# Filter taps on TensorE, gated products and projections written out and merged, and the experts' rows cleared in front of the differential attention

## The chip, the cores and the metric

One core of a Trainium2 chip runs the whole program. The metric is the device time of one execution in microseconds (us). Of the kernel before there are three timed runs, with a median of 5686.62 us (5684.95 to 5691.09), and one profiled execution. TensorE is PE in the profile (PEld are its weight loads), VectorE is DVE, ScalarE is ACT, GpSimd is POOL and SyncE is SP, which issues most transfers.

## The reference, cut to what matters

The program is two pairs of transformer layers in float32, on 512 latent tokens and 256 context tokens with 1024 channels. The first pair is a gated delta-rule mixer and a grouped-query attention. The second pair is a layer that mixes an mLSTM with a differential attention, followed by a SwiGLU feed-forward, and a layer with a gated convolution, followed by a mixture of eight experts. These are the lines that the change bears on:

```python
# projections: p = u @ w_in, split by columns (q, k, v, z of the attention; q, k, v, o of the mLSTM)
p = jax.nn.softmax(s1, axis=-1) - lam * jax.nn.softmax(s2, axis=-1)     # differential attention
y = (jax.nn.silu(u @ w1) * (u @ w3)) @ w2                               # SwiGLU, 2816 inner columns
a, g = jnp.split(u @ pw1_w + pw1_b, 2, axis=-1)                         # convolution layer
h = a * jax.nn.sigmoid(g)
h = depthwise_conv(h, dw_w) + dw_b                                      # 31 taps, each channel by itself
h = jax.nn.silu(layernorm(h, ln_g, ln_b))
y = h @ pw2_w + pw2_b
# experts: slot_tok and slot_g start as zeros; rows that no token fills stay zero
```

## The kernel before

Activations lie with 128 channels on the partitions and tokens along the free dimension, so a [1024, 512] array is 8 tiles of 128x512. Every stage is a block of its own with one instruction stream for each engine and its own semaphores; the five engines meet at the end of a block before any of them begins the next. There is no planner: the order of the work is written out by hand, stage after stage, in `program` and `second_block`.

`linear` (L395) computes one projection. SP loads one 128-column weight tile for each slot of a ring of `unroll` slots; TensorE multiplies it with all tokens, one matmul for each of the 8 contraction tiles and each span of tokens (256 context and 512 latent, or 512 latent alone); VectorE or ScalarE takes the result out of PSUM. TensorE and the others run in loops (`Fori`) of `unroll` tiles, and at the head of a round TensorE waits until all tiles of the rounds before have been taken:

```python
pe.wait_ge(w_ready[s], r * 16 + 16)
pe.wait_ge(taken, r * unroll)
```

The attention's projections are three such blocks (`att_kv`, `att_q`, `att_z`), those of the mLSTM four (`mq`, `mk`, `mv`, `mo`). Each begins with its own weight loads.

`gated_up` (L2149) does a pair of tiles at a time: 2 x 8 matmuls of 128x512 into two PSUM banks, an activation on the first by ScalarE (L2334 for the feed-forward, L2346 for the convolution), and the product with the second by VectorE (L2335, L2347). Two pairs make a round, with the same wait for `taken` at its head. The feed-forward has 22 pairs. For the convolution layer (8 pairs, 4 rounds) `depthwise` (L2205) is called in VectorE's stream at the end of each round: 31 taps for each of the two tiles, one pass over 512 columns each (L2219 the first tap, L2222 the others), alternating between the two tiles. VectorE does not take the next pair before these taps are done, and TensorE's next round waits for that.

Between the two, `zero_edges` (L2365) clears 15 columns on each side of `padded` and a 128x1024 tile `zeros`, and SP writes this tile to all the experts' rows in device memory: 16 blocks of `moe_rows_in` and 15 of `moe_rows_out`, 512 KB each (L2385). GpSimd waits for these writes when it scatters tokens to the experts, some 400 us later. The weights of the convolution's first pairs are next in SP's order (L2167).

The differential attention is `attend` (L1388), fully written out: 16 units of scores, exponentials, transposes and products; it issues no transfer. `token_major` stands before it and `head_norm` behind it.

Of the kernel before, what the change touches and what calls it, by code (L numbers as in the profile page):

```python
# [54 lines left out]
def spans_of(n):  # L55

    return [(0, CTX), (CTX, LAT)] if n == TOK else [(0, LAT)]
# [337 lines left out]
def linear(k, name, w, src, kt_n, nt, spans, evacuate, unroll=2, on="vector", extra=None):  # L395
# [6 lines left out]
    with ExitStack() as c:  # L402
# [35 lines left out]
        block.vector(take) if on == "vector" else block.scalar(take)  # L438

# [1119 lines left out]
def mlstm_project(k, u, raw_q, raw_k, mv, mo):  # L1559
# [589 lines left out]
def gated_up(k, name, w, src, n_pairs, take_first, take_second, then=None):  # L2149

    nc = k.nc
    U = 2
    with ExitStack() as c:
# [6 lines left out]
        rounds = n_pairs // U  # L2162

        @block.sync
        def _(sp):
            for s in range(U):
                sp.dma_start(ring[:, s, :, :], w[s]).then_inc(w_ready[s], 16)  # L2167
            with sp.Fori(1, rounds) as r:
                for s in range(U):
                    sp.wait_ge(pair_done, r * U + (s + 1 - U))  # L2170
                    sp.dma_start(ring[:, s, :, :], w[r * U + s]).then_inc(w_ready[s], 16)

        @block.tensor
        def _(pe):
            with pe.Fori(0, rounds) as r:
                for s in range(U):
                    pe.wait_ge(w_ready[s], r * 16 + 16)
                    pe.wait_ge(taken, r * U)
                    for half in range(2):
                        for kt in range(KT):  # L2180
                            last = nc.tensor.matmul(k.ps[:, 2 * s + half, :], ring[:, s, half, kt * P:(kt + 1) * P], src(kt),  # L2181
                                                    start=(kt == 0), stop=(kt == KT - 1))
                    last.then_inc(pair_done, 1)

        @block.scalar
        def _(act):
            with act.Fori(0, rounds) as r:
                for s in range(U):
                    act.wait_ge(pair_done, r * U + (s + 1))
                    act.wait_ge(taken, r * U)  # L2190
                    take_first(r * U + s, act_out[:, s, :], k.ps[:, 2 * s, :]).then_inc(first_taken, 1)

        @block.vector
        def _(dve):
            with dve.Fori(0, rounds) as r:
                for s in range(U):
                    dve.wait_ge(first_taken, r * U + (s + 1))
                    take_second(r * U + s, act_out[:, s, :], k.ps[:, 2 * s + 1, :]).then_inc(taken, 1)
                if then is not None:
                    dve.wait_ge(taken, r * U + U)  # L2200
                    then(dve, r)
            dve.wait_ge(taken, n_pairs)


def depthwise(k, padded, y, tap):  # L2205


    nc = k.nc

    def convolve(dve, r):  # L2210
        for j in range(CONV_W):
            for i in range(2):
                if j:
                    dve.wait_ge(tap[i], r * CONV_W + j)
                out = y[:, bass.ds(r * 2 + i, 1), :].rearrange("p a n -> p (a n)")
                src = padded[:, bass.ds(r * 2 + i, 1), j:j + LAT].rearrange("p a n -> p (a n)")
                w = k.vec("dw_taps")[:, bass.ds(r * (2 * CONV_W) + (i * CONV_W + j), 1)]
                if j == 0:
                    nc.vector.tensor_scalar(out, src, w, k.vec("l1_conv_dw_b")[:, bass.ds(r * 2 + i, 1)], ALU.mult,  # L2219
                                            ALU.add).then_inc(tap[i], 1)  # L2220
                else:
                    nc.vector.scalar_tensor_tensor(out, src, w, out, ALU.mult, ALU.add).then_inc(tap[i], 1)  # L2222
    return convolve
# [52 lines left out]
def second_block(k, x):  # L2276
# [4 lines left out]
    with ExitStack() as c:  # L2281
# [30 lines left out]
        with ExitStack() as c1:  # L2312
# [15 lines left out]
    c_moe = ExitStack()  # L2328
    zeros = sb(c_moe, "zeros", [P, D])
# [9 lines left out]
    with ExitStack() as c:  # L2339
        u, padded, y = k.u[:, :, 0:LAT], sb(c, "padded", [P, KT, LAT + CONV_W - 1]), sb(c, "y4", [P, KT, LAT])  # L2340
        norm_modulate(k, "n4", x, u, LAT, k.vec("l1_mix_pre_g"), [(0, LAT, mod(104, 2), mod(96, 2))])
        zero_edges(k, padded, zeros)
        edge = CONV_W // 2
        bias = k.vec("l1_conv_pw1_b")
        gated_up(k, "pw1", k.io["pw1"], lambda kt: u[:, kt, :], KT,
                 lambda t, tmp, ps: nc.scalar.activation(tmp, ps, ACT.Sigmoid, bias=bias[:, bass.ds(t + KT, 1)]),  # L2346
# [15 lines left out]
    c_moe.close()  # L2362


def zero_edges(k, padded, zeros):  # L2365


    nc = k.nc
# [684 lines left out]
```

## Time and profile before

| | us |
|---|---|
| median of three timed runs | 5686.62 |
| the profiled execution's own time | 5692.4 |
| its span on the core | 5690.8 |
| TensorE busy | 4744.4 (83%) |
| VectorE busy | 1636.6 (29%) |
| ScalarE busy | 1026.9 (18%) |
| GpSimd busy | 195.1 (3%) |

The span runs from the first to the last instruction of the core; 1.6 us of the profiled time lie outside it. Busy time is a sum over instructions. A float32 matmul shows as two MATMUL and two LDWEIGHTS records. The ends of TensorE's records are modelled, so a record overlaps the next one a little. "Idle before" is the time in which an engine had nothing running, and what it names is what ended that time.

### The profile page before, as it was taken

To read this page: it belongs to the slowest core of one execution; us is meant where nothing else is said; L and a number is where in the kernel's file an instruction comes from. 1 tells how busy PE (TensorE), PEld (TensorE's weight loads), DVE (VectorE), ACT (ScalarE), POOL (GpSimd) and SP (SyncE) were. 2 spreads that over 40 slices of the span, in tenths; PEclk is the share of its full clock that TensorE was granted. 3 is DMA by queue.
4 is the path that set the end of the run, shared out by engine and by line. 5 is a ranking of instruction groups with operands and counts; after the bars stand their busy time and mean duration, and the time that the engine had idled before them with its cause. 6 is when DMAs were issued, how large, how long until landed. Compare 5 with 4: busy or idle time off the path is not lost. (4 is left out here: it accounts for less than half of the span.)

```text
span 5690.8 us, 78492 instructions
## 1 busy us (share of the span) xinstructions
PE 4744.4 (83%) x32970; PEld 3211.1 (56%) x32970; DVE 1636.6 (29%) x3498; ACT 1026.9 (18%) x1749; POOL 195.1 (3%) x333
## 2 busy tenths in 40 slices
PE   6789999999977897867867899664599999999996
PEld 2356766676675444434543344222277777777775
DVE  0245565555551104322553100256200000000001
ACT  1223333333321104211122100101100000000001
POOL 0000010010110000000000000000000000000000
PEclk8799999999988998978988999877699999999998
DMA  9400000000001110011100122130277777777774
GB/s 412 176 27 17 26 26 22 20 26 26 9 30 52 37 67 5 30 38 41 33 5 30 66 74 93 54 130 22 84 301 293 281 286 281 273 284 293 276 293 161
DMA packets 86560, 668.09 MB, mean 117 GB/s; under 512 B 8800, under 2 KB 12128, under 8 KB 41568
## 3 DMA queue, kind: packets, MB, share of 16 engines
q1 hardware_dynamic: 80336, 641.80, 29.4%
q0 software_dynamic: 5904, 21.50, 1.0%
q8 instruction: 266, 4.36, 0.3%
q14 instruction: 54, 0.44, 0.0%
HBM read 630.49 MB, written 32.77 MB: 117 GB/s over the span
## 5 line engine op out<-in xcount | busy, mean ns | idle before, releaser
L2693 PEld LDWEIGHTS ps<-mr_xg,mr_up_ring 128*128 128x128 f32 x8448 | 991.8, 196 | 138.4 <-issue 138.4
L2693 PE MATMUL ps<-mr_xg,mr_up_ring 128*128 128x128 f32 x8448 | 995.4, 280 | 70.7 <-issue 69.4
L666 PE MATMUL ps<-u,dn_ring 128*128 128x256 f32 (+1 forms) x1536 | 588.6, 513 | 46.4 <-ACT dn_eg L939 39.3
L2747 DVE TENSOR_TENSOR mr_hidden<-mr_act,ps 128x256 f32<-128x256 f32 x144 | 57.4, 399 | 1482.1 <-ACT mr_act L2728 1482.1
L2705 PE MATMUL ps<-mr_down_ring,mr_hidden 128*128 128x512 f32 x1056 | 477.0, 592 | 0.0
L666 PEld LDWEIGHTS ps<-u,dn_ring 128*128 128x128 f32 x1536 | 274.4, 194 | 186.2 <-issue 102.0
L2181 PE MATMUL ps<-arena,ffn_ring 128*128 128x512 f32 x704 | 307.5, 598 | 29.1 <-DVE hidden L2335 15.2
L2728 ACT ACTIVATE mr_act<-ps 128x256 f32<-128x256 f32 x144 | 52.6, 366 | 1380.6 <-PE ps L2693 1380.6
L2705 PEld LDWEIGHTS ps<-mr_down_ring,mr_hidden 128*128 128x128 f32 x1056 | 189.6, 191 | 183.6 <-issue 183.6
L774 PE MATMUL ps<-dn_y,dn_xx 64*64 64x64 f32 x3840 | 241.2, 224 | 37.4 <-ACT dn_y L1009 37.1
L2181 PEld LDWEIGHTS ps<-arena,ffn_ring 128*128 128x128 f32 x704 | 133.8, 191 | 202.8 <-issue 179.4
L774 PEld LDWEIGHTS ps<-dn_y,dn_xx 64*64 64x64 f32 x3840 | 195.6, 137 | 90.5 <-ACT dn_y L1009 90.5
L1228 DVE TENSOR_TENSOR dn_xx<-dn_xx,ps 128x512 f32<-128x512 f32 x240 | 164.2, 684 | 282.1 <-PE ps L777 275.7
L777 PE MATMUL ps<-dn_xx,dn_y 64*64 64x64 f32 x3840 | 236.0, 221 | 0.0
L777 PEld LDWEIGHTS ps<-dn_xx,dn_y 64*64 64x64 f32 x3840 | 196.5, 138 | 0.0
L427 PE MATMUL ps<-arena,dn_out_ring 128*128 128x256 f32 (+1 forms) x512 | 167.9, 490 | 28.3 <-DMA dn_out_ring<-dn_w_out 23.9
L2181 PE MATMUL ps<-arena,pw_ring 128*128 128x512 f32 x256 | 120.0, 632 | 82.2 <-DMA pw_ring<-pw 55.4
L427 PE MATMUL ps<-hidden,ffn_d_ring 128*128 128x512 f32 x352 | 154.0, 600 | 9.5 <-DMA ffn_d_ring<-ffn_down 8.6
L2222 DVE SCALAR_TENSOR_TENSOR y<-padded,small,y x240 | 159.4, 746 | 0.0
L758 PEld LDWEIGHTS ps<-dn_xx,dn_mt 64*64 64x64 f32 x3840 | 123.0, 135 | 59.0 <-issue 26.0
L427 PEld LDWEIGHTS ps<-arena,dn_out_ring 128*128 128x128 f32 x512 | 97.9, 192 | 98.6 <-issue 84.9
L1009 ACT ACTIVATE dn_y<-ps 128x256 f32<-128x256 f32 x288 | 103.2, 382 | 262.7 <-PE ps L758 218.9
(513 smaller groups left out, 5549.4 us busy)
## 6 DMA issues: line engine op xcount, KB each, us to landing
mr_up_ring<-moe_up SPq DMA_DIRECT2D x120, 2048.0 KB, 8.5
mr_down_ring<-moe_down SPq DMA_DIRECT2D x120, 1024.0 KB, 7.9
mod_ring<-mod_w SPq DMA_DIRECT2D x36, 2048.0 KB, 11.5
dn_ring<-dn_w SPq DMA_DIRECT2D x48, 512.0 KB, 3.5
mr_up_ring<-moe_up_narrow SPq DMA_DIRECT2D x24, 1024.0 KB, 4.8
ffn_ring<-ffn_up SPq DMA_DIRECT2D x22, 1024.0 KB, 4.7
mr_down_ring<-moe_down_narrow SPq DMA_DIRECT2D x24, 512.0 KB, 3.4
ffn_d_ring<-ffn_down SPq DMA_DIRECT2D x8, 1408.0 KB, 6.7
```

What stands on the lines that cost most here:

```text
L427: last = nc.tensor.matmul(k.ps[:, s * len(spans) + b, 0:n], ring[:, s, kt * P:(kt + 1) * P], src(kt, t0, n), start=(kt == 0), stop=(kt == ...
L666: done = nc.tensor.matmul(k.ps[:, bank + b, 0:n], ring[:, i % RING, kt * P:(kt + 1) * P], u[:, kt, t0:t0 + n], start=(kt == 0), stop=(kt = ...
L758: last = nc.tensor.matmul(k.ps[half, a, col:col + H], mt[half, level % 2, n, :], xx[half, n, 0, :], start=True, stop=True)
L774: nc.tensor.matmul(k.ps[half, 2 + a, col:col + H], xx[half, n, 1, :], y[half, n, :], start=True, stop=True)
L777: last = nc.tensor.matmul(k.ps[half, 2 + a, col + H:col + P], y[half, n, :], xx[half, n, 1, :], start=True, stop=True)
L1009: nc.scalar.activation(y[:, 4 * a:4 * a + 4, :].rearrange("p n t -> p (n t)"), k.ps[:, a, 0:4 * H], ACT.Copy).then_inc(y_ready, 1)
L1228: nc.vector.tensor_tensor(both, both, k.ps[:, 2 + a, :].rearrange("p (n x) -> p n x", n=4), ALU.subtract).then_inc(xx_ready, 1)
L2181: last = nc.tensor.matmul(k.ps[:, 2 * s + half, :], ring[:, s, half, kt * P:(kt + 1) * P], src(kt), start=(kt == 0), stop=(kt == KT - 1))
L2222: nc.vector.scalar_tensor_tensor(out, src, w, out, ALU.mult, ALU.add).then_inc(tap[i], 1)
L2693: last = nc.tensor.matmul(k.ps[:, ch % 2, (m * width + f) * P:(m * width + f + 1) * P], up_ring[:, ch % UR, at * P:(at + 1) * P], xg[:, kt ...
L2705: last = nc.tensor.matmul(k.ps[:, 4 + half, :], hidden[:, ch % 2, f * P:(f + 1) * P], down_ring[:, ch % DR, f * D + half * BANK:f * D + (h ...
L2747: nc.vector.tensor_tensor(hidden[:, ch % 2, 0:n], act_out[:, ch % 2, 0:n], k.ps[:, ch % 2, n:2 * n], ALU.mult).then_inc(h_ready, 1)
```

## The change

- A new function `linears` runs several projections in one block. A ring of four weight slots and four pairs of PSUM banks is shared by all tiles of all projections, every instruction is written out without loops, and TensorE waits for the tile four back instead of for a whole round. The attention's three and the mLSTM's four projections become one call each.
- `gated_up` is written out without loops, and its PSUM banks go from two pairs to four, so TensorE waits for the pair four back. Its weight ring stays at two slots. The feed-forward alone uses it now.
- `gated_convolution` takes the place of `gated_up` with `depthwise` in the convolution layer. Of the 31 taps of each tile, TensorE does the last 8 (16 for the last pair of tiles): one matmul for a tap, with a diagonal matrix of that tap's weights as the stationary operand and the shifted input as the moving one, summed in PSUM banks 4 to 7. ScalarE makes the diagonal matrices by scaling the identity. VectorE does the remaining 23 (15) taps and then adds TensorE's sum. On TensorE the taps of a pair of tiles stand behind the projection of the next pair.
- The clearing of the experts' rows becomes `clear_rows` and stands between `token_major` and `attend` of the differential attention, and a new empty block `rows_are_clear` behind `attend` waits for the writes to land. `zero_edges` keeps the two small memsets.

```diff
+def linears(k, name, src, kt_n, jobs):
...
+    S = 4
...
+            for g, w, t, _, _, _ in steps:
+                if g >= S:
+                    sp.wait_ge(tile_done, g + 1 - S)
+                sp.dma_start(ring[:, g % S, :], w[t]).then_inc(w_ready[g % S], 16)
...
+            for g, _, _, spans, _, _ in steps:
+                pe.wait_ge(w_ready[g % S], 16 * (g // S + 1))
+                if g >= S:
+                    pe.wait_ge(free[g % S], g // S)
+                for kt in range(kt_n):
+                    for b, (t0, n) in enumerate(spans):
+                        last = nc.tensor.matmul(k.ps[:, 2 * (g % S) + b, 0:n], ring[:, g % S, kt * P:(kt + 1) * P],
+                                                src(kt, t0, n), start=(kt == 0), stop=(kt == kt_n - 1))
+                last.then_inc(tile_done, 1)
...
-    linear(k, "mq", k.io["l0_w_mq"], src, KT, PAIRS, lat, take_q)
-    linear(k, "mk", k.io["l0_w_mk"], src, KT, PAIRS, spans_of(TOK), take_k)
-    linear(k, "mv", k.io["l0_w_mv"], src, KT, PAIRS, spans_of(TOK), take_tile(k, "vector", mv))
-    linear(k, "mo", k.io["l0_w_mo"], src, KT, PAIRS, lat, take_tile(k, "scalar", mo, ACT.Sigmoid), on="scalar")
+    linears(k, "mlstm", src, KT, [
+        (k.io["l0_w_mq"], PAIRS, lat, take_q, "vector"),
...
+    U, BANKS = 2, 4
...
+            for t in range(n_pairs):
+                pe.wait_ge(w_ready[t % U], 16 * (t // U + 1))
+                if t >= BANKS:
+                    pe.wait_ge(taken, t + 1 - BANKS)
+                for half in range(2):
+                    for kt in range(KT):
+                        last = nc.tensor.matmul(k.ps[:, 2 * (t % BANKS) + half, :], ring[:, t % U, half, kt * P:(kt + 1) * P],
+                                                src(kt), start=(kt == 0), stop=(kt == KT - 1))
+                last.then_inc(pair_done, 1)
...
+def gated_convolution(k, w, src, bias, padded, y):
...
+    by_pe = [8] * (pairs - 1) + [16]
...
+        added = lambda p: sum(CONV_W - by_pe[q] + 1 for q in range(p + 1))
...
+            for t in range(KT):
+                if t >= 2:
+                    sp.wait_ge(projected, t - 1)
+                sp.dma_start(ring[:, t % 2, :, :], w[t]).then_inc(w_ready[t % 2], 16)
...
+            def project(p):
+                for t in (2 * p, 2 * p + 1):
+                    pe.wait_ge(w_ready[t % 2], 16 * (p + 1))
+                    if p:
+                        pe.wait_ge(gated, t - 1)
...
+            def filter_(p):
+                n = by_pe[p]
+                for t in (2 * p, 2 * p + 1):
+                    pe.wait_ge(diag_ready, t + 1)
+                    pe.wait_ge(gated, t + 1)
+                    if p > 1:
+                        pe.wait_ge(tap[t % 2], added(p - 2))
+                    for i in range(n):
+                        j = CONV_W - n + i
+                        last = nc.tensor.matmul(k.ps[:, 4 + t % 4, :], diag[:, t % 2, i, :], padded[:, t, j:j + LAT],
+                                                start=(i == 0), stop=(i == n - 1))
+                    last.then_inc(filtered, 1)
...
+            project(0)
+            for p in range(1, pairs):
+                project(p)
+                filter_(p - 1)
+            filter_(pairs - 1)
...
+                for t in (2 * p, 2 * p + 1):
+                    if p:
+                        act.wait_ge(filtered, t - 1)
+                    for i in range(n):
+                        at = t * CONV_W + CONV_W - n + i
+                        last = nc.scalar.activation(diag[:, t % 2, i, :], k.ident, ACT.Copy, scale=taps[:, at:at + 1])
+                    last.then_inc(diag_ready, 1)
...
+            def add(p):
+                for t in (2 * p, 2 * p + 1):
+                    dve.wait_ge(filtered, t + 1)
+                    dve.wait_ge(tap[t % 2], added(p) - 1)
+                    nc.vector.tensor_tensor(y[:, t, :], y[:, t, :], k.ps[:, 4 + t % 4, :], ALU.add).then_inc(tap[t % 2], 1)
...
+            def sum_taps(p):
...
+                for j in range(CONV_W - by_pe[p]):
...
+            gate(0)
+            sum_taps(0)
+            for p in range(1, pairs):
+                gate(p)
+                add(p - 1)
+                sum_taps(p)
+            add(pairs - 1)
...
+            zeros = sb(c1, "zeros", [P, D])
+            clear_rows(k, zeros)
             attend(k, "diff", dq, dk, vtok, od, 1, 4, False, 2, float(HW) ** -0.5, weights=weight[:, :])
+            rows_are_clear(k)
             head_norm(k, "dn2", od, 4, mix[:, 4:8, :], k.vec("diff_norm_g"), k.con("ln_rest"))
...
-        zero_edges(k, padded, zeros)
...
+        zero_edges(k, padded)
+        gated_convolution(k, k.io["pw1"], lambda kt: u[:, kt, :], k.vec("l1_conv_pw1_b"), padded, y)
...
-            nc.vector.memset(padded[:, :, 0:edge], 0.0)
-            nc.vector.memset(padded[:, :, edge + LAT:LAT + 2 * edge], 0.0)
             nc.vector.memset(zeros[:, :], 0.0).then_inc(zeroed, 1)
-            dve.wait_ge(zeroed, 1)
...
             for rows, n in ((k.moe_in, BLOCKS + 1), (k.moe_out, BLOCKS)):
                 sp.dma_start(rows.rearrange("(b p) d -> p b d", p=P),
                              zeros[:, :].unsqueeze(1).broadcast_to([P, n, D])).then_inc(k.rows_cleared, 16)
+def rows_are_clear(k):
...
+            sp.wait_ge(k.rows_cleared, 32)
...
+                    linears(k, "att_in", lambda kt, t0, n: u[:, kt, t0:t0 + n], KT, [
+                        (k.io["att_w_kv"], 4, spans_of(TOK), take_tile(k, "vector", kv), "vector"),
+                        (k.io["att_w_qz"][0:KT], KT, lat, take_tile(k, "vector", q), "vector"),
+                        (k.io["att_w_qz"][KT:2 * KT], KT, lat, take_tile(k, "scalar", z, ACT.Silu), "scalar")])
```

## Rows read from the trace of the kernel before

**Rows 1.** The head of the page: span of the profiled execution.
```profile
span 5690.8 us, 78492 instructions
```

**Rows 2.** Stretches: start:end, length, busy time by engine, granted clock, DMA share, GB/s.
```profile
2939.00:3033.00 94.00, 65.76 (x416) 47.45 (x416) 68.50 (x148) 41.62 (x80) 0.00 (x0) 0.91 0.00 1
3182.00:3477.00 295.00, 279.83 (x646) 121.55 (x645) 13.73 (x20) 24.77 (x30) 0.00 (x0) 1.00 0.19 68
3682.00:3727.00 45.00, 0.00 (x0) 0.00 (x0) 0.73 (x1) 0.00 (x0) 0.00 (x0) 0.50 0.98 385
3727.00:3930.00 203.00, 121.64 (x258) 52.55 (x259) 168.49 (x256) 10.63 (x12) 0.00 (x0) 0.79 0.10 36
```

**Rows 3.** TensorE's groups in the merged stages: busy, mean ns, idle before and its enders.
```profile
L427 PE MATMUL ps<-u,att_z_ring 128*128 128x512 f32 x128 | 58.5, 620 | 5.7 <-DMA att_z_ring<-att_w_qz 4.9 <-ACT arena L1531 0.8
L427 PE MATMUL ps<-u,att_q_ring 128*128 128x512 f32 x128 | 58.0, 615 | 6.1 <-DMA att_q_ring<-att_w_qz 5.2 <-DVE att_q L1531 0.9
L427 PE MATMUL ps<-arena,mv_ring 128*128 128x512 f32 (+1 forms) x128 | 44.6, 512 | 6.5 <-DMA mv_ring<-l_w_mv 5.3 <-DVE m_v L1531 1.2
L427 PE MATMUL ps<-arena,mk_ring 128*128 128x512 f32 (+1 forms) x128 | 44.5, 511 | 6.3 <-DMA mk_ring<-l_w_mk 5.1 <-DVE m_raw_k L1571 1.2
L427 PE MATMUL ps<-u,att_kv_ring 128*128 128x512 f32 (+1 forms) x128 | 43.8, 505 | 17.1 <-DMA att_kv_ring<-att_w_kv 15.9 <-DVE att_kv L1531 1.2
L427 PE MATMUL ps<-arena,mo_ring 128*128 128x512 f32 x64 | 30.9, 645 | 5.9 <-DMA mo_ring<-l_w_mo 5.1 <-ACT m_o L1531 0.8
L427 PE MATMUL ps<-arena,mq_ring 128*128 128x512 f32 x64 | 29.8, 625 | 13.0 <-DMA mq_ring<-l_w_mq 12.1 <-DVE m_raw_q L1567 0.9
```

**Rows 4.** TensorE in order of time, first three feed-forward rounds: start, us, [idle before].
```profile
3154.35 30.21 PE L2181 MATMUL ps<-arena,ffn_ring 128*128 128x512 f32 x64 [13.93 <-DMA ffn_ring<-ffn_up]
3186.07 27.73 PE L2181 MATMUL ps<-arena,ffn_ring 128*128 128x512 f32 x64 [1.52 <-DVE hidden L2335]
3215.33 27.73 PE L2181 MATMUL ps<-arena,ffn_ring 128*128 128x512 f32 x64 [1.52 <-DVE hidden L2335]
```

**Rows 5.** The convolution layer in order of time, from clearing rows to its statistics.
```profile
3681.82 0.91 DVE L2378 MEMSET zeros<- 128x1024 f32 x1 [0.16 <-issue]
3682.76 0.41 SPq L2385 DMA_DIRECT2D moe_rows_in<-zeros  x1
3683.22 8.89 SPq L2385 DMA_DIRECT2D moe_rows_out<-zeros  x1
3692.51 20.04 SPq L2167 DMA_DIRECT2D pw_ring<-pw  x2
3727.70 30.25 PE L2181 MATMUL ps<-arena,pw_ring 128*128 128x512 f32 x64 [55.43 <-DMA pw_ring<-pw]
...
3843.18 1.41 DVE L2347 SCALAR_TENSOR_TENSOR padded<-ps,small,pw_act 128x512 f32 x2
3844.90 1.00 DVE L2219 TENSOR_SCALAR y<-padded,small  x2 [0.31 <-DVE padded L2347]
3845.82 39.84 DVE L2222 SCALAR_TENSOR_TENSOR y<-padded,small,y  x60
...
3928.37 10.00 PE L2241 MATMUL ps<-y,const 128*128 128x512 f32 x16 [53.91 <-PEq L2155]
```

**Rows 6.** A transfer by line: KB each, median us from issue to landing.
```profile
ffn_ring<-ffn_up SPq DMA_DIRECT2D x22, 1024.0 KB, 4.7
```

**Rows 7.** Groups: ScalarE on a 128x128 tile, VectorE on 128x512 out of PSUM.
```profile
L1758 ACT ACTIVATE mg_mag<-mg_mag 128x128 f32<-128x128 f32 x1 | 0.3, 309 | 2.5 <-DVE mg_mag L1694 2.5
L1350 DVE TENSOR_TENSOR rq_prod<-ps,rope_sb 128x512 f32<-128x512 f32 x12 | 8.2, 685 | 7.3 <-PE ps L1332 7.3
```

**Rows 8.** In order of time: a block in which only SP works, and TensorE behind it.
```profile
2907.63 0.34 SPq L144 DMA_DIRECT2D rope_sb<-rope  x1
2911.45 6.44 PE L1332 MATMUL ps<-mix,rope_sb 128*128 128x512 f32 x8 [7.80 <-PEq L138]
```

**Rows 9.** TensorE at the head of one round of the experts' loop.
```profile
4251.64 8.58 PE L2693 MATMUL ps<-mr_xg,mr_up_ring 128*128 128x128 f32 x61 [3.24 <-issue]
```

More of the change, by code:

```diff
@@ L2161, in gated_up @@
         block = c.enter_context(nc.Block())
-        rounds = n_pairs // U
         @block.sync
         def _(sp):
[L2166 to L2171, printed above, removed]
+            for t in range(n_pairs):
+                if t >= U:
+                    sp.wait_ge(pair_done, t + 1 - U)
+                sp.dma_start(ring[:, t % U, :, :], w[t]).then_inc(w_ready[t % U], 16)
@@ L2173, in _ @@
         @block.tensor
         def _(pe):
[L2175 to L2178, printed above, removed]
+            for t in range(n_pairs):
+                pe.wait_ge(w_ready[t % U], 16 * (t // U + 1))
[6 more added lines that the diff above has]
+                last.then_inc(pair_done, 1)
@@ new lines, in _ @@
+        @block.scalar
+        def _(act):
+            for t in range(n_pairs):
+                act.wait_ge(pair_done, t + 1)
+                if t >= U:
+                    act.wait_ge(taken, t + 1 - U)
+                take_first(t, act_out[:, t % U, :], k.ps[:, 2 * (t % BANKS), :]).then_inc(first_taken, 1)
+        @block.vector
+        def _(dve):
+            for t in range(n_pairs):
+                dve.wait_ge(first_taken, t + 1)
+                take_second(t, act_out[:, t % U, :], k.ps[:, 2 * (t % BANKS) + 1, :]).then_inc(taken, 1)
+            dve.wait_ge(taken, n_pairs)
@@ L2179, in _ @@
                     for half in range(2):
                         for kt in range(KT):
[L2181 to L2183 removed]
+                            last = nc.tensor.matmul(k.ps[:, 2 * (t % 2) + half, :], ring[:, t % 2, half, kt * P:(kt + 1) * P],
+                                                    src(kt), start=(kt == 0), stop=(kt == KT - 1))
@@ L2193, in _ @@
         @block.vector
         def _(dve):
[L2195 to L2223, printed above, removed]
@@ new lines, in sum_taps @@
+            def sum_taps(p):
+                first = added(p - 1)
+                dve.wait_ge(gated, 2 * p + 2)
+                for j in range(CONV_W - by_pe[p]):
+                    for t in (2 * p, 2 * p + 1):
+                        source, weight = padded[:, t, j:j + LAT], taps[:, t * CONV_W + j:t * CONV_W + j + 1]
+                        if j == 0:
+                            nc.vector.tensor_scalar(y[:, t, :], source, weight, k.vec("l1_conv_dw_b")[:, t:t + 1],
+                                                    ALU.mult, ALU.add).then_inc(tap[t % 2], 1)
+                        else:
+                            dve.wait_ge(tap[t % 2], first + j)
+                            nc.vector.scalar_tensor_tensor(y[:, t, :], source, weight, y[:, t, :], ALU.mult,
+                                                           ALU.add).then_inc(tap[t % 2], 1)
@@ L2226, in layer_norm_silu @@
+            gate(0)
[5 more added lines that the diff above has]
+            add(pairs - 1)
+            for s in range(2):
+                dve.wait_ge(tap[s], added(pairs - 1))
 def layer_norm_silu(k, y):
@@ L2327, in second_block @@
     recycle(k)
-    c_moe = ExitStack()
-    zeros = sb(c_moe, "zeros", [P, D])
     with ExitStack() as c:
```

111 lines of the change are left out of this document (81 added, 30 removed).

## The prediction, made before the changed kernel ran

> **What bounds the kernel now.** I read the page first, then the table of stretches, then TensorE's groups in the stages that the diff touches, and last the convolution layer in order of time. On the page the reader is to see that no engine fills the span of 5690.8 us [rows 1], and that TensorE is the busiest at 83%. The stages differ, though, so the change has to be priced stage by stage.
>
> In the feed-forward TensorE works almost without a pause, at a granted clock of 1.00, the upper level of 2.4 GHz [rows 2]. In the convolution layer VectorE is busy for 168.49 of 203 us, TensorE for 121.64, and the granted clock is 0.79 [rows 2]: VectorE's taps are the bound there. In the 45 us ahead of it no engine works, and the transfers are busy to 0.98 [rows 2]. In the projections TensorE's idle time is ended by a transfer at the head of each block and by the taking of a round in its middle [rows 3]. All of these stand in one line, with the five engines meeting between blocks, so what a stage loses or gains goes into the end unchanged.
>
> **Pace of TensorE.** A round of 64 records takes 27.73 us; the last record is 0.59 us long, so 63 spacings take 27.14 us, which is 0.431 us for a record. The first round behind an idle time of 13.93 us takes 30.21, so the climb from the lower level costs 2.5 us [rows 4]. An idle time of 1.52 us costs no such climb, as the rounds behind one are 27.73 again [rows 4].
>
> **The change part by part** (gains positive).
>
> *Attention projections.* Three blocks become one; the idle times inside go: 1.2 in att_kv, 6.1 at att_q, 5.7 at att_z, together 13.0 us [rows 3]. Of the 17.1 in front of att_kv the transfer's 15.9 stays. Two climbs of 2.5 go: 5.0. Gain 18.0. Nothing becomes late in their place: a 512 KB tile lands well within the 6.9 us (16 records) of TensorE's work on a tile, as half the size of a tile that lands in 4.7 us [rows 6], and with four slots it is asked for three tiles ahead; taking a tile is one or two copies.
>
> *mLSTM projections.* Four blocks become one: 0.9 + 6.3 + 6.5 + 5.9 = 19.6 us of idle time [rows 3], and three climbs, 7.5. Gain 27.1.
>
> *Feed-forward.* Rounds start at 3186.07 and 3215.33, 29.26 us apart [rows 4]; 64 records at the pace take 27.6. Eleven rounds have ten joins: 10 x 1.7 = 17. With four pairs of banks the product of a pair is needed three pairs later, 41 us. The ring of two slots still has 13.8 us for a load of 4.7 [rows 6]. Gain 17. At the joins of the two items above the same overlap of 0.2 us a join is left out; it adds 2 at most.
>
> *Start of the convolution.* SP issues the two clearing writes at 3682.76 and 3683.22, the second for 8.89 us, and gets to the weights only at 3692.51; these land behind the writes, and TensorE starts at 3727.70 [rows 5]. With the writes gone the weights are issued about when the first write was, 3682.8, and land like other 1 MB tiles after 4.7 us [rows 6]: start at 3687.5. Gain 40. What is late next is the landing itself.
>
> *Taps on TensorE.* TensorE's records: the projection 8 pairs x 32 = 256; the taps 2 x 2 x (8+8+8+16) = 160. These 416 at 0.431 are 179.3 us. VectorE's passes are 39.84/60 = 0.664 us [rows 5], so a pair of tiles with 23 taps takes 1.0 + 44 x 0.664 = 30.2, one with 15 takes 19.6, a gate pair 1.41 [rows 5], an add 0.69 [rows 7]. From TensorE's first matmul, with the climb: projections end at 30.1, 57.7, 99.0, 140.4; taps at 71.4, 112.8, 154.2, 181.7. VectorE: taps of the first pair 31.8 to 62.0; gate to 63.4; add behind TensorE, 72.2; taps to 102.4; gate to 103.8; add 113.6; taps to 143.8; gate to 145.2; add 155.0; taps to 174.6; last add behind 181.7. Each gate is 8 to 9 us ahead of the projection or tap matmuls that wait for it (63.4 before 71.4, 103.8 before 112.8, 145.2 before 154.2), so TensorE never waits, and the stage goes from VectorE's bound to TensorE's. If VectorE were slower by more than those 8 us a pair, the excess would appear. ScalarE's diagonals cost 0.309 each [rows 7]: 8 for a tile are 2.5 us, the 16 of the last pair's first tile 4.9, of which 6.9 are there while TensorE does the tile in front. End: 181.7 + 0.2 + 0.69 + 0.4 = 183.0, against 3928.37 - 3727.70 = 200.7 [rows 5]. Gain 17.7. The price of a matmul on input shifted by one element and on a diagonal is in no row: from below the 0.431 of a record of this size, and from above twice that, 0.862, as at half the clock (the 16 statistics records, part of them at the lower level, take 10.00 [rows 5], 0.62 each, in between). I take 0.431, the nearest in shape and level.
>
> *Statistics behind it.* The 16 records take 10.00 now, behind 53.91 us of idle time [rows 5]. After it TensorE will have been idle for about 1.5 us, so at the upper level they take 6.9. Gain 3.1, from 0 to 3.1.
>
> *Clearing the rows.* The steps that move are a memset (0.91), two writes issued by SP (0.41 and 8.89) [rows 5] and two ends of blocks. They pass SP's loads for the output projection, the feed-forward and the convolution; `attend` itself issues none. GpSimd's scatter still finds the rows cleared long before. What is behind SP in its block is everyone: there is a block in which only SP works, and TensorE starts 3.8 us after SP's issue, when PE's own sequencer passes that block's end [rows 8]. So `attend` starts when SP is through: from the memset at 3681.82 to SP's next issue at 3692.51 are 10.7 us [rows 5], and with half a microsecond for each of two block ends the cost is 11.7. The Trainium skill, "DMA: Bandwidth & Descriptors", section "Issuing engines are not separate DMA queues", has the initiation of a DMA as "usually small relative to the DMA itself"; by that rule each write would be issued in about 0.41, the part would cost 3.4, and the sum would be 8 us better; the row of 8.89 speaks against it. The writes then last some 45 us [rows 2] and `attend` 94, with a DMA share of 0.00 [rows 2], so the new wait behind it, with SP's loads for the output projection queued after it, costs nothing. Only code fetches meet them there. Their price under load: at the head of an experts' round TensorE stands for 3.24 us by "issue" [rows 9]; none to three such stalls are possible, 0 to 10 us. I take 1.2. Cost 12.9; bounds 1 (no engine waits for SP) and 22.
>
> **Sum.** 18.0 + 27.1 + 17 + 40 + 17.7 + 3.1 - 12.9 = 110.0. Against the profiled execution's 5692.4 this is 5582.4. That execution is 5.8 us above the median of 5686.62, so the median should be 5686.6 - 110 = 5576.6; I say 5577.
>
> **Rivals.**
> 1. *SP's issue does not hold the others.* If the writes are taken at once, or only SP stands, 12.9 falls to 1 to 4: 5565 to 5568. For it: no engine is seen waiting for SP in the convolution, as all wait for weights. Against: the start of TensorE behind SP [rows 8]. Chance 0.12.
> 2. *Tap matmuls are dearer.* At 0.862 a record the 160 cost 69 us more, and the convolution loses 51 instead of gaining 18: 5646. For it: no row has such an operand. Against: the same records, columns and engine. Chance 0.07.
> 3. *Written-out code has to be fetched.* The loops of the four stages become 416 + 384 + 384 + 704 = 1888 matmul records in a line with as many weight loads. The experts' round has 792 matmul records and shows stalls of about 3.3 us at its head [rows 9]; two for each 792 would be five, 16 us: 5593. Against: the stalls stand at a branch back, and in `attend`, written out, TensorE's waits in 94 us belong to other engines. Chance 0.12.
> 4. *Slower: TensorE stays at its lower level.* If the convolution's 416 records ran at 1.2 GHz, they would take 359 us instead of 179, and the whole change would lose 69: 5756. It decides from the point where 110/0.431 = 255 of the 416 records are at that level. For it: the stage has a granted clock of 0.79 now [rows 2]. Against: that belongs to its idle times, and the feed-forward, the same kind of stream, has 1.00 [rows 2]. Chance 0.03.
>
> **How the numbers follow.** The forecast has 0.66. Its own range is 5565 to 5590 (bounds of the clearing, joins, statistics). Rivals 1 and 3 lie at its edges; rival 2 and 4 and half of what lies beyond stay outside. Range 5557 to 5602. What a measurement of this kernel can tell from no change is about 0.2%, 11 us. Rival 4 is the slower case; 0.02, taken from rivals 2 and 4 where only a part of the records is dear, would end within 0.2%. So faster 0.95, same 0.02, slower 0.03.
>
> **What would show it.** In the profile after: one att_in and one mlstm group of TensorE with no idle time inside; feed-forward joins gone; TensorE's first convolution matmul about 5 us after SP's issue; the stage about 183 us long at a granted clock near 1.00 with VectorE idle for TensorE's sums; an idle time of some 11 us of all engines before `attend`, and `attend` still about 94. It would be wrong if tap records were spaced wider than 0.431, if TensorE stood for "gated" in the convolution, if "issue" ended idle times inside the written-out stages, or if `attend` grew by tens of microseconds under the writes.

## The result, and the profile after

The changed kernel takes 5501.53 us in the median of four executions (5481.23 to 5506.09); the kernel before, beside it, 5688.85. The ratio is 0.9664, with a 95% interval of 0.9639 to 0.969. That is faster by 187 us; forecast were 110 (5577, range 5557 to 5602). The direction was right, and the time lies 56 us below the range.

The profiled execution is the fastest of the four, 5481.23 us, so against the profiled execution of before (5692.4) it has to account for 211 us. The head of its page, and the row of its code fetches, which was 266 packets and 4.36 MB before:

```profile
span 5479.6 us, 77896 instructions
...
q8 instruction: 187, 3.06, 0.2%
```

The stretches that answer [rows 2], `attend`, the feed-forward, the 44 us in front of the convolution, and the convolution (start:end, length, busy time of TensorE, weight loads, VectorE, ScalarE and GpSimd, granted clock, DMA share, GB/s):

```profile
2897.00:2994.00 97.00, 67.10 (x416) 47.46 (x416) 68.25 (x148) 41.62 (x80) 0.00 (x0) 0.86 0.35 143
3118.00:3431.00 313.00, 304.89 (x705) 134.80 (x705) 15.10 (x22) 13.13 (x22) 0.00 (x0) 0.99 0.22 76
3588.00:3632.00 44.00, 11.48 (x16) 3.47 (x16) 24.23 (x42) 19.90 (x27) 0.00 (x0) 0.68 0.10 35
3632.00:3832.00 200.00, 196.09 (x448) 85.79 (x448) 125.53 (x192) 36.65 (x99) 0.00 (x0) 0.98 0.10 35
```

The empty stretch is gone: what lies in front of the convolution now are the norms, not a wait at a DMA share of 0.98. The convolution has TensorE busy for 196 of 200 us at a clock of 0.98, and VectorE for 126. TensorE's groups that answer [rows 3 to 5], with their idle time and what ended it:

```profile
L2231 PE MATMUL ps<-arena,ffn_ring 128*128 128x512 f32 x704 | 304.7, 596 | 14.0 <-DMA ffn_ring<-ffn_up 14.0
L474 PE MATMUL ps<-u,att_in_ring 128*128 128x512 f32 (+1 forms) x384 | 153.2, 562 | 16.1 <-DMA att_in_ring<-att_w_kv 16.1
L474 PE MATMUL ps<-arena,mlstm_ring 128*128 128x512 f32 (+1 forms) x384 | 139.2, 525 | 12.0 <-DMA mlstm_ring<-l_w_mq 12.0
L2285 PE MATMUL ps<-arena,gc_ring 128*128 128x512 f32 x256 | 113.5, 605 | 15.1 <-DMA gc_ring<-pw 15.1
L2298 PE MATMUL ps<-padded,gc_diag 128*128 128x512 f32 x160 | 69.2, 592 | 0.0
```

Each stage waits once, for its first weights, and never inside; a tap record takes as long as a projection record (592 and 605 ns). In front of `attend`, in order of time:

```profile
2889.20 0.91 DVE L2506 MEMSET zeros<- 128x1024 f32 x1 [7.17 <-PEq L1417]
2890.14 0.41 SPq L2512 DMA_DIRECT2D moe_rows_in<-zeros  x1
2890.60 8.22 SPq L2512 DMA_DIRECT2D moe_rows_out<-zeros  x1
2899.24 0.54 PEld L1478 LDWEIGHTS ps<-d_kv,mix 64*128 64x128 f32 x4 [11.82 <-issue]
2899.26 2.93 PE L1478 MATMUL ps<-d_kv,mix 64*128 64x384 f32 x8 [11.61 <-PEq L2500]
```

SP is busy issuing until 2898.82, and `attend` starts 0.4 us behind it.

The table compares stages in the two profiled executions, from TensorE's first record of a stage to a first record behind it, each read to 0.1 us. The attention's projections are taken to the first rotary matmul on `att_kv`, the mLSTM's to the first matmul with `mm_ring`, the convolution to the second set of statistics, and the loop to `gr_got`.

| stage | before | after | gain | forecast |
|---|---|---|---|---|
| attention projections | 189.0 | 169.0 | 20.0 | 18.0 |
| mLSTM projections | 214.3 | 184.9 | 29.4 | 27.1 |
| rotary tables to output projection (clearing, `attend`) | 138.6 | 152.5 | -13.9 | -12.9 |
| feed-forward, first half | 331.3 | 312.7 | 18.6 | 17 |
| second half, norms, start of convolution | 242.1 | 201.3 | 40.8 | 40 |
| convolution and statistics | 212.7 | 192.3 | 20.4 | 20.8 |
| experts' loop | 1526.2 | 1433.9 | **92.3** | **0** |

Every term of the sum came out within 2.5 us, and together they gave 115. Of the 96 that are left, 92 lie in one stage that the change doesn't touch, and 4 in small differences of the others. The loop's TensorE group on the page of the kernel before, with 69.4 us of idle time ended by "issue", in stalls like those of [rows 9]:

```profile
L2693 PE MATMUL ps<-mr_xg,mr_up_ring 128*128 128x128 f32 x8448 | 995.4, 280 | 70.7 <-issue 69.4
```

And among TensorE's groups after, with 3.3:

```profile
L2844 PE MATMUL ps<-mr_xg,mr_up_ring 128*128 128x128 f32 x8448 | 969.1, 276 | 4.5 <-issue 3.3 <-ACT mr_xg L2871 1.3
```

Before, each pass of that loop but the first (120.3) took about 126 us, and 7 to 10 packets on the queue of instructions fell into each of the twelve. After, a pass takes 117.3; only the first (6 packets, as its code is new) and the third (9 packets, 123.6 us) fetch their code. The head of the fourth pass:

```profile
4361.70 1.88 PE L2856 MATMUL ps<-mr_down_ring,mr_hidden 128*128 128x512 f32 x4
4363.42 14.45 PE L2844 MATMUL ps<-mr_xg,mr_up_ring 128*128 128x128 f32 x128
```

The loop turns from its last four records to 128 of the next pass with no gap. In a pass of before the same stretch had two stalls, 3.22 and 3.42 us:

```profile
4872.73 1.88 PE L2705 MATMUL ps<-mr_down_ring,mr_hidden 128*128 128x512 f32 x4
4877.82 1.82 PE L2693 MATMUL ps<-mr_xg,mr_up_ring 128*128 128x128 f32 x14 [3.22 <-issue]
4883.07 7.15 PE L2693 MATMUL ps<-mr_xg,mr_up_ring 128*128 128x128 f32 x48 [3.42 <-issue]
```

The 128 records after and between them took 1.9 us longer; 3.2 + 3.4 + 1.9 = 8.5 are nearly all of the 8.6 by which that pass of 125.9 was longer.

### The profile page after: what moved, and what is told of

Same layout as the page of the kernel before. It is cut to its first block and busy times, and to the rows that moved or that the text cites. A ratio compares the mean times of both kernels' runs of the same rounds, so it can differ in the third digit from the quotient of the medians.

```text
span 5479.6 us, 77896 instructions
## 1 busy us (share of the span) xinstructions
PE 4756.6 (87%) x33130; PEld 3212.7 (59%) x33130; DVE 1588.3 (29%) x3426; ACT 1031.4 (19%) x1814; POOL 195.2 (4%) x333
## 3 DMA queue, kind: packets, MB, share of 16 engines
q8 instruction: 187, 3.06, 0.2%
## 5 line engine op out<-in xcount | busy, mean ns | idle before, releaser
L2844 PEld LDWEIGHTS ps<-mr_xg,mr_up_ring 128*128 128x128 f32 x8448 | 968.2, 193 | 68.0 <-issue 67.5
L2844 PE MATMUL ps<-mr_xg,mr_up_ring 128*128 128x128 f32 x8448 | 969.1, 276 | 4.5 <-issue 3.3
L474 PE MATMUL ps<-u,att_in_ring 128*128 128x512 f32 (+1 forms) x384 | 153.2, 562 | 16.1 <-DMA att_in_ring<-att_w_kv 16.1
L225 PE MATMUL ps<-mod_ring,mod_cond 128*32 128x512 f32 x576 | 101.8, 845 | 55.8 <-DMA mod_ring<-mod_w 55.6
```

Source lines behind the costliest of these rows:

```text
L225: last = nc.tensor.matmul(k.ps[j * COND_COLS:(j + 1) * COND_COLS, s, :], cond[:, kt, :], ring[:, s, kt, :], start=(kt < STRIPS), stop=(kt ...
L474: last = nc.tensor.matmul(k.ps[:, 2 * (g % S) + b, 0:n], ring[:, g % S, kt * P:(kt + 1) * P], src(kt, t0, n), start=(kt == 0), stop=(kt == ...
L2844: last = nc.tensor.matmul(k.ps[:, ch % 2, (m * width + f) * P:(m * width + f + 1) * P], up_ring[:, ch % UR, at * P:(at + 1) * P], xg[:, kt ...
```

## The experiments

### Why did the experts' loop get faster?

Theory 1: the place of the loop's code in TensorE's program, moved by the edits ahead of it, decides whether it has to be fetched again in every pass. Theory 2: the buffer of zeros, no longer held during the second half, moved the tiles of the later stages. Theory 3: the earlier clearing leaves the memory or the queues in a better state. Three kernels put waits that are long fulfilled into TensorE's stream, where nothing but the place of what follows changes:

```diff
+        for _ in range(180):      # in the kernel before; 64 or 210 in the kernel after
+            pe.wait_ge(k.rows_cleared, 32)
         turn(0)
         used = blocks_used(pe)
```

**180 waits in the kernel before.**

> The kernel before, with 180 waits that are already fulfilled added to TensorE's stream ahead of the experts' loop (TensorE stands idle there for a transfer), so that only the place of the loop's code changes. Theory 1 (place of the code): in the kernel before, the experts' loop fetches its code again in every pass (9 blocks of 16 KB a pass, 125.9 us a pass), in the changed kernel in almost none (117.3 us a pass), because the loop lies otherwise across the blocks of code; shifted, it stays loaded: passes of about 117 us, some 90 fewer fetches, 5595 to 5620 us. Theory 2 (the cleared tile that no longer lies in the on-chip memory moves the rings) and theory 3 (the earlier clearing leaves the experts' rows or transfers in a better state): no change, 5689 us.

Measured: 5585.9 us (5581.2 to 5588.4), ratio 0.9821 [0.9805, 0.9838]. 180 waits that hold nothing up make the kernel before 103 us faster, 9 more than the edge of what was expected. On its page, the code fetches and the loop's group:

```profile
q8 instruction: 165, 2.70, 0.2%
...
L2695 PE MATMUL ps<-mr_xg,mr_up_ring 128*128 128x128 f32 x8448 | 966.8, 276 | 1.3 <-ACT mr_xg L2722 1.3
```

No stall by "issue" is left, passes take 117.3 us, and 101 of the 266 packets of code are gone. Theory 1 holds, in this kernel without any of the edits; 2 and 3 can't explain it.

**64 waits in the kernel after.**

> The changed kernel with 64 such waits ahead of the experts' loop. Theory 1: as the loop's code moves by 64 instructions, it lies across one block more again, every pass fetches, passes of about 125.9 us, 5570 to 5595 us. Theories 2 and 3: as the changed kernel, 5500 us.

Measured: 5529.5 (5526.7 to 5535.1), 8 to 10 packets of code in every pass, passes of 122.5. Right in kind, but the expected 5570 was too high by 40 us: there is one long stall a pass here, not two. At the head of a pass:

```profile
4740.69 16.18 PE L2846 MATMUL ps<-mr_xg,mr_up_ring 128*128 128x128 f32 x128 [3.59 <-issue]
```

3.6 us, and 128 records in 16.18 us where 14.45 do without the stall: the 5.2 us a pass. In four of the other passes a second gap follows, of 0.5 to 1.0 us.

**210 waits in the kernel after.**

> The changed kernel with 210 such waits ahead of the experts' loop. Theory 1: the loop is moved to the middle of the good places, so at most one pass fetches, passes of about 117.3 us, 5475 to 5495 us, and its runs lie closer together than the changed kernel's (5481 to 5506). Theories 2 and 3: as the changed kernel, 5500 us, with its spread.

Measured: 5475.1 (5468.0 to 5482.2); one pass with fetches, the first. So the kernel after, as given, still loses some of its passes, and this one doesn't.

**The unused tile kept** where the zeros were, through the second half, so that the tiles lie where they lay before:

```diff
     recycle(k)
+    c_moe = ExitStack()
+    sb(c_moe, "unused", [P, D])
...
+    c_moe.close()
```

> The changed kernel, with a 128x1024 tile kept allocated where the tile of zeros was before, unused, so that all later tiles lie at the addresses of the kernel before. Theory 2: the experts' loop becomes as slow as before, 5570 to 5595 us. Theories 1 and 3: no change, 5500 us.

Measured: 5477.4 (5472.4 to 5503.2), passes of 117.3 as well. Theory 2 falls. The 5500 expected by the other two theories was missed, though the code lies where it lies in the kernel after: at this place executions of one kernel lie up to 31 us apart. The profiled one here, the fastest, fetched in the first pass alone; what the slower ones did is in no trace.

With both kernels rid of the fetches, 5585.9 - 5475.1 = 110.8 us remain, which is what the edits themselves give; the forecast's sum was 110.0. Between the two profiled executions the six stages of the table that were forecast give 113.6.

### Which places are good?

The first idea was that the loop stays loaded where it covers seven blocks of code and not eight, so that its place within one block decides. A pass is 1647 instructions of TensorE in the trace: 800 matmul records (with the 8 transposes of the next rows), as many weight loads, and 47 of the sequencer. The Trainium skill, "Runtime: NRT & Kernel Launch", section "Instruction fetch mechanics", has code refilled in blocks of 16 KiB (256 instructions; 2048 for TensorE in all), and says that a taken branch whose target is outside the current window of two blocks forces a fetch ahead of going on. On the block the trace agrees: the packets are 16.4 KB each (3.06 MB in 187), and in the written-out feed-forward of the kernel after one comes every 247 to 263 instructions of TensorE. On the window it does not, and the measurement decides: with 210 waits this loop of 6.4 blocks branched back eleven times without a packet. Six more numbers of the same waits:

> After with 22 waits that are long fulfilled in TensorE's stream ahead of the experts' loop. Theory P (what counts is where the loop begins within a block of code): counted in the program and reduced by whole blocks, before's loop begins 22 places behind after's, so this kernel should do as before did: 9 fetches and two stalls of 3.3 us in each pass, passes of 126 us, 5475 + 103 = 5578 (5570 to 5590). Rival Q (something else of the kernel before made its loop fetch, as its place counted from the head of the program, or its loop-written stages): no fetches, passes of 117.3, 5470 to 5500. The Trainium skill, "Runtime: NRT & Kernel Launch", section "Instruction fetch mechanics", has a block of 16 KiB as 256 instructions, which is the block by which the places are reduced here.

> The same with 140 waits. Theory P1 (the loop stays loaded where its some 1656 instructions cover seven blocks of code and not eight; after, at the edge, still does, and 210 does): 140 lies in the same stretch of places, so no fetches, passes of 117.3, 5475 (5468 to 5483). Rival P2 (the good places are only the 40 or so around those of 210 and 180 in the kernel before): 9 fetches a pass, passes of 122 to 126, 5529 to 5580.

> The same with 90 waits. Theory P1 (seven blocks or eight): with after at the edge, the places up to some 119 behind it are bad, so about 9 fetches in each pass, passes of 122 to 126, 5529 to 5580. Rival P3 (only a few places around 22 and 64 are bad): no fetches, 5475.

> After with 466 waits that are long fulfilled ahead of the experts' loop in TensorE's stream: 256 more than in the kernel with 210, which had no fetches in the loop. Theory P (the place within a block of 256 instructions decides): as with 210, no fetches, passes of 117.3, 5475 (5467 to 5485). Rival W (the place counted over several blocks decides): 9 fetches a pass, 5500 to 5580.

> The same with 396 waits, 256 more than in the kernel with 140, which had 9 fetches and two stalls a pass. Theory P: as with 140, passes of 126, 5574 (5565 to 5585). Rival W: another number of stalls, passes of 117 or 123, 5475 or 5540.

> The kernel before with 256 such waits. Theory P: as before, passes of 126, 5689 (5680 to 5697). Rival W: no fetches or one stall a pass, 5586 to 5645.

The last two columns are explained behind the table.

| kernel, waits | us | passes of 12 with fetches | usual pass | waits as instructions | left in the block |
|---|---|---|---|---|---|
| after, 0 | 5501.5 | 2 | 117.3 | 0 | 97 |
| after, 22 | 5508.1 | 5 | 117.3 to 125.0 | 11 | 86 |
| after, 64 | 5529.5 | 12 | 122.5 | 32 | 64 |
| after, 90 | 5545.0 | 12 | 123.2 | 45 | 52 |
| after, 140 | 5574.1 | 12 | 126.3 | 70 | 26 |
| after, 210 | 5475.1 | 1 | 117.3 | 105 | 248 |
| after, 396 | 5475.9 | 1 | 117.3 | 198 | 155 |
| after, 466 | 5484.7 | 1 | 117.3 | 233 | 120 |
| before, 0 | 5688.9 | 12 | 126 | 0 | 28 |
| before, 180 | 5585.9 | 1 | 117.3 | 90 | 194 |
| before, 256 | 5589.0 | 1 | 117.3 | 128 | 156 |

At 22 both theories missed. Seven or eight blocks held at 90 and seemed to miss at 140, and a period of one block, which 466 against 210 would allow, seemed to fail twice, at 396 against 140 and at 256 against 0 in the kernel before. But these expectations take a wait for one instruction. Without waits the pages count 78492 instructions before and 77896 after; the heads with 180 and 256 waits in the kernel before, and with 140 and 396 in the kernel after, are:

```profile
span 5583.6 us, 78582 instructions
span 5587.2 us, 78620 instructions
span 5569.1 us, 77966 instructions
span 5473.1 us, 78094 instructions
```

That is 90, 128, 70 and 198 more: two of these waits make one instruction. So 256 more waits move the loop by half a block, and the two comparisons say nothing against a period of one.

Where the loop lies in its block can be read from the second stall. With 22 waits and with 140:

```profile
4252.65 5.06 PE L2846 MATMUL ps<-mr_xg,mr_up_ring 128*128 128x128 f32 x43 [3.21 <-issue]
4258.68 9.76 PE L2846 MATMUL ps<-mr_xg,mr_up_ring 128*128 128x128 f32 x85 [0.96 <-issue]
```

```profile
4749.74 1.88 PE L2858 MATMUL ps<-mr_down_ring,mr_hidden 128*128 128x512 f32 x4
4755.12 3.12 PE L2846 MATMUL ps<-mr_xg,mr_up_ring 128*128 128x128 f32 x13 [3.50 <-issue]
4760.82 3.40 PE L2846 MATMUL ps<-mr_xg,mr_up_ring 128*128 128x128 f32 x18 [2.58 <-issue]
```

Wherever a pass has a second stall, it comes 43 records after the first with 22 waits, 32 with 64, 26 with 90, 13 with 140, and 14 in the kernel before. A record and its weight load are two instructions, so in the kernel after these are 86, 64, 52 and 26 instructions; with the 11, 32, 45 and 70 of the waits they add up to 96 or 97 each time. So the second stall stays at one place of the code while the head of the loop moves towards it, as the head of the next block would; with 140 waits a packet of code begins at 4758.56, inside that stall. "Left in the block" in the table is the distance to this place, and for the kernels without a second stall an estimate from the 97 and the 28, the waits and a block of 256.

In the order of this column the eleven kernels fall into line: with 120 or more left only the first pass fetches, with 97 two passes do, with 86 five, and with 64 or less all twelve, the dearer the fewer are left. 1647 instructions are six blocks and 111 instructions, so a loop that begins with about 111 or more left covers seven blocks, and with fewer eight, give or take the few instructions between the loop's head and its first record. The first idea fits all eleven, then; but the count was corrected after the runs, and no kernel was run to test it afresh. Why eight blocks do not stay loaded, and why at 97 and 86 some passes are spared, stays open.

The 5484.7 with 466 waits does not come from the loop: from the second set of statistics to the loop's first matmul are 195.1 us, and 181.0 with 210 waits.

### The terms of the sum

These four hold the loop at a place without fetches (6 or 7 packets in the first pass, none in the others), so they compare with 5475.1, the kernel after with 210 waits. The number of waits for this was chosen with a wait as one instruction, so it is not the same place in all four.

**SP's issue inside `attend`.**

```diff
-            clear_rows(k, zeros)
-            attend(k, "diff", dq, dk, vtok, od, 1, 4, False, 2, float(HW) ** -0.5, weights=weight[:, :])
-            rows_are_clear(k)
+            attend(k, "diff", dq, dk, vtok, od, 1, 4, False, 2, float(HW) ** -0.5, weights=weight[:, :], zeros=zeros)
...
+            @block.sync
+            def _(sp):
+                sp.wait_ge(zeroed, 1)
+                for rows, n in ((k.moe_in, BLOCKS + 1), (k.moe_out, BLOCKS)):
...
+                sp.wait_ge(k.rows_cleared, 32)
...
+                nc.vector.memset(zeros[:, :], 0.0).then_inc(zeroed, 1)
```

> After, with the two clearing writes and the wait for them in SP's own stream inside `attend`, the memset at the head of VectorE's stream there, and no block of their own; 214 waits keep the experts' loop of TensorE at the place it has in c_after_shift210 (5475.1 us), so that only the clearing differs. Theory (the forecast's step: everyone waits at the end of a block for SP's issue): the 11 us of SP's issue and the two block ends leave the path, the stage from the rotary tables to the output projection falls from 152.5 to about 141 us, and the time is 5464 (5460 to 5468). Rival 1 (SP's issue holds nobody; what made the stage longer is the writes' traffic under `attend`): the stage stays at 152 and the time at 5475 (5471 to 5479). Rival 2 (in one block with `attend`, its start meets the writes' traffic and code has to be fetched under load): 5478 to 5490.

Measured: 5464.8 (5459.9 to 5467.1), 10.2 us less; the stage goes from 152.6 to 139.2, nearly all of the 13.9 that clearing had cost. In order of time:

```profile
2896.05 1.56 PE L1488 MATMUL ps<-d_kv,mix 64*128 64x384 f32 x8 [1.30 <-PEq L1417]
2896.30 0.91 DVE L1579 MEMSET zeros<- 128x1024 f32 x1 [7.17 <-PEq L1417]
2897.24 0.41 SPq L1469 DMA_DIRECT2D moe_rows_in<-zeros  x1
2897.65 0.96 DVE L1550 TENSOR_REDUCE diff_mx<-ps 128x1 f32<-128x768 f32 x1 [0.44 <-PE ps L1488]
2897.70 8.24 SPq L1469 DMA_DIRECT2D moe_rows_out<-zeros  x1
```

SP issues just as long, 8.24 us, but TensorE has started 1.2 us earlier than SP's first issue, and nobody waits. The forecast's reading of [rows 8] holds; its rival 1 and the traffic fall. The edit takes away two block ends as well, so their share is not told apart from that of SP's issue.

**6, 6, 6 and 14 taps on TensorE.**

```diff
-    by_pe = [8] * (pairs - 1) + [16]
+    by_pe = [6, 6, 6, 14]
```

> After, with 6, 6, 6 and 14 instead of 8, 8, 8 and 16 of the 31 taps on TensorE (VectorE does 25, 25, 25 and 17); 18 waits keep the experts' loop at the place of c_after_shift210 (5475.1). Theory (the stage is bound by TensorE, whose records are 0.431 us each, taps included): 2 x 2 x 8 = 32 records fewer, 13.8 us, while VectorE's 25 taps of a pair, 34 us with the gate and the sums 36, stay within TensorE's 38 a pair; stage from 183 to 169, time 5461 (5458 to 5465). Rival 1 (VectorE or the sums bind at the joins of pairs): the stage does not fall, 5472 to 5480 or above. Rival 2 (tap records dearer than projection records, 0.862): 27 us fewer, 5448.

Measured: 5466.6 (5458.7 to 5467.0), 8.5 us less in the medians, whose executions spread over 8 to 14 us, and 1.6 above the edge of what was expected. The profiles are closer: from the first projection to the second set of statistics in `layer_norm_silu` 177.6 us against 190.8, that is 13.2 for the 32 records, 0.41 each. Their group in this kernel, 32 records and 13.8 us below the one shown above:

```profile
L2298 PE MATMUL ps<-padded,gc_diag 128*128 128x512 f32 x128 | 55.4, 592 | 0.0
```

The stage is bound by TensorE, and taps cost what projections cost; rival 2 of the forecast falls.

**Clearing put back** in front of the convolution (`clear_rows` called ahead of `zero_edges`, and not ahead of `attend`; `rows_are_clear` left out).

> After, with the clearing back where it stood in the kernel before, in a block in front of the clearing of the edges and the convolution; 212 waits keep the experts' loop at the place of c_after_shift210 (5475.1). Theory (the two terms of the forecast, 40 gained at the start of the convolution and 13 lost in front of `attend`, measured 40.8 and 13.9 between the two kernels): 5475 + 40.8 - 13.9 = 5502 (5497 to 5507). Rival (the writes' price in front of the convolution was one of clearing and the loop-by-loop projection together; with the written-out one the weights come in time): 5461 to 5480.

Measured: 5500.8 (5500.1 to 5505.7), 25.7 more; expected were 27. The start of the convolution is later by 39.6 (240.9 against 201.3) and the stage of `attend` shorter by 14.0 (138.6 against 152.6). On SP's queue in front of the convolution:

```profile
3614.32 0.41 SPq L2511 DMA_DIRECT2D moe_rows_in<-zeros  x1
3614.78 8.89 SPq L2511 DMA_DIRECT2D moe_rows_out<-zeros  x1
3624.95 19.23 SPq L2274 DMA_DIRECT2D gc_ring<-pw  x2
```

The two loads of weights take 19.23 us to issue behind the writes, as in [rows 5], where the kernel after needs 0.80 for them. Both terms of the forecast are confirmed with their signs.

**Both edits together.**

> Both edits together, clearing issued by SP within `attend` and 6, 6, 6 and 14 taps on TensorE, with 22 waits for the place of the experts' loop. Theory: the two gains lie in different stages and add, 5475 - 11 - 14 = 5450 (5444 to 5456). Rival (they don't add, or one of them falls): 5461 to 5478.

Measured: 5447.9 (5443.8 to 5453.4), ratio 0.9579 [0.9563, 0.9595], the fastest here: 54 us below the kernel after as given, of which 26 by the place of the loop and 27 by the two edits.

## Why the prediction was right, and where it failed

*Right, each with its size.* Attention projections 20.0 for 18.0, mLSTM 29.4 for 27.1, and feed-forward 18.6 for 17: the idle times inside went. The surplus of some 2 us in each of the first two is more than the 2 that the forecast left out for both; it lies in TensorE's busy time, which fell from 160.3 to 153.2 and from 149.8 to 139.2, by 7.1 and 10.6 where the climbs were put at 5.0 and 7.5. The start of the convolution 40.8 for 40, shown by putting the writes back. The convolution with its statistics 20.4 for 20.8: bound by TensorE, at 0.431 a record, as the change of taps showed.

*Right in the wait, with some luck in the size.* Clearing -13.9 for -12.9, as everyone does wait for SP's issue: TensorE's idle time in front of `attend` went from 1.3 to 11.6, which is 10.3 of it. The other 3.6 are not the stall by code fetches that the forecast put at 1.2. `attend` itself is 1.3 longer, with 2.93 us for its first eight records and 1.56 where it does not stand behind SP, and 2.4 more lie between its last product and the output projection. Issuing the second write took 8.22 us, of 39.7 to its landing. The Trainium skill, "DMA: Bandwidth & Descriptors", section "Issuing engines are not separate DMA queues", calls this time usually small beside the DMA; the measurement decides against it here. By that rule the term would have been some 4.4 by the forecast's own parts; its 3.4 leaves out the two block ends.

*The step that failed.* The sum priced the stages that the diff touches, and took every other stage at its old length. With "all of these stand in one line, ... so what a stage loses or gains goes into the end unchanged" it let the experts' loop, 1526 of 5691 us, stand at nothing. That loop lost 92 us in the profiled execution, and 100 where no pass fetches. The stalls had been seen: rival 3 took the 3.24 us of [rows 9] as a price for the code that the change adds, and put them down to the branch back. It did not ask why a loop that has run once has to be fetched again, nor whether the change moves that loop. The runs with nothing but waits ahead of the loop show that its place decides: 28 instructions left in the block before, with two stalls in every pass but the first, and 97 after, with one stall in all. The written-out stages themselves showed no stall by "issue" after, so rival 3 in its own sense falls, and the same row carried a gain of more than five times its price on the other side.

*What could have been known.* A first price was in the trace: 69.4 us of idle time ended by "issue" in one group, with 7 to 10 packets of code in each pass. A change of TensorE's instructions ahead could take them away, so a case of 110 and some 69 more, some 5508, belonged beside the others. It would still have been short of the 92 to 100, as each stall also slows the records behind it. The direction could be told in part: with all twelve passes fetching already, a move had much to gain and little to lose, as the dearest of the eleven kernels has passes of 126.3 against 126. That the place would come out as a good one was not in the forecast, and could be had only by counting TensorE's instructions.

## What to carry to other kernels

Look for idle time by "issue" at the head of a long loop together with instruction packets in every pass: it is a cost that any edit of that engine's earlier code can take away or bring, and waits that are already fulfilled, put ahead of the loop, tell what it is worth: 180 of them did here. Count from the trace how many instructions they are. A loop of 1647 instructions was fetched again wherever it began with 64 or fewer left in its block of 256. Compare two kernels with that cost absent from both, or a gain of 110 us is read as 187. And a long issue of a write belongs into a block where other engines work, not in a block of its own.

## What the runs showed of the hardware that was not expected

- TensorE's loop of 1647 instructions a pass ran with no fetch of code behind its first pass, or with 7 to 10 packets in every pass, by its place: passes of 117.3, 122.5 to 123.2 or 126 us. Eleven kernels fit one order, by the instructions left in the block of code in which it begins. At 97 and 86 left single passes fetch (the third pass of the kernel after; the second, third, fifth and sixth with 22 waits).
- Two waits of this kind in a row are one instruction of TensorE: 180 of them raise the page's count by 90.
- A stall of about 3.3 us costs in most passes some 1.8 us more behind it: the 128 records at the head of a pass take 16.18 us and not 14.45.
- The two writes of 8192 and 7680 KB under `attend` (DMA share 0.35) did not lengthen it once it ran: from its first transpose to its last product it takes 78.8 us after and 79.1 before, and from its first score 94.2 and 92.9.
- The issue of two loads on SP took 0.8 us together, or 19 to 20 us where the two large writes were ahead of them.
